# First pass of a fused decoder layer: weight splits on POOL, scale and shift on ScalarE, c loaded as one row

### What does this kernel compute?

```python
cs = jax.nn.silu(c)                                   # c: (1, 2048)
mod = cs @ ada_w + ada_b                              # 6 vectors of 2048: shift, scale, gate, twice
sh1, sc1, g1, sh2, sc2, g2 = jnp.split(mod, 6, axis=-1)
h = rms_norm(x, norm1_g) * (1 + sc1) + sh1            # x: (512, 2048)
u = h @ w_in + b_in                                   # 2048 -> 4096
a, gt = jnp.split(u, 2, axis=-1)
u = causal_depthwise_conv31(a * sigmoid(gt), w_dw) + b_dw
y = silu(layer_norm(u, ln_g, ln_b)) @ w_out + b_out
x = x + g1 * y
h = rms_norm(x, norm2_g) * (1 + sc2) + sh2
x = x + g2 * (square(relu(h @ w1)) @ w2)              # 2048 -> 8192 -> 2048
return rms_norm(x, final_g)
```

### Which lines change?

VectorE no longer makes `wlo` in the first pass: POOL makes all of units 0 to 9 there (it made unit 9 before). POOL's three small instructions for each chunk go; ScalarE makes scale and shift in two activations of 128 x 1. `c` is loaded as one row of 8 KB in place of 1 MiB, and four matmuls against a row of ones spread it over the partitions. The taps of the convolution (`w_dw`) are split from the parameter load and loaded behind `ada`. VectorE's order in the loop is changed, ScalarE's `split_hi` comes behind `h_first` of its chunk and not ahead of it, and TensorE takes the last unit's first chunk as soon as that is ready (`chunk_first`).

```diff
-            sp.dma_start(csb[:], c.partition_broadcast(P)).then_inc(c_in, 16)
+            sp.dma_start(csb[0:1, :], c.rearrange("(a n) -> a n", a=1)).then_inc(c_in, 16)
...
-            sp.dma_start(pr[:], par).then_inc(par_in, 16)
+            sp.dma_start(pr[:, 0:COL["w_dw"]], par[:, 0:COL["w_dw"]]).then_inc(par_in, 16)
...
             load_ada0(ADA0 - 1)
+            sp.dma_start(pr[:, COL["w_dw"]:NPAR], par[:, COL["w_dw"]:NPAR]).then_inc(taps_in, 16)
...
-            def outer_units(q, h0, order=range(8)):
+            def outer_units(q, h0, order=range(8), chunk_first=False):
...
                 pe.wait_ge(wlo_done, q + 8)
+                kks = (0, 1)
+                if chunk_first:
+                    pe.wait_ge(hhi_done, h0 + KC - 1)
+                    for o in range(8):
+                        high(o, 1, o, ch(hhi, KC - 2), False)
+                    pe.wait_ge(hlo_done, h0 + KC - 1)
+                    for o in range(8):
+                        high(o, 1, o, ch(hlo, KC - 2), False)
+                        low(o, 1, o, ch(hhi, KC - 2), False)
+                    kks = (1,)
                 pe.wait_ge(hlo_done, h0 + KC)
                 for n, o in enumerate(order):
-                    for kk in range(2):
+                    for kk in kks:
...
             pe.wait_ge(ones_set, 1)
+            pe.wait_ge(c_in, 16)
+            for n in range(D // T):
+                pe.matmul(ps[:, n, :], ones[0:1, :].to_broadcast([1, P]), csb[0:1, n * T:(n + 1) * T], start=True,
+                          stop=True, skip_group_check=True).then_inc(c_spread, 1)
...
-            outer_units(A0, 0)
+            outer_units(A0, 0, chunk_first=True)
...
-            act.wait_ge(c_in, 16)
-            act.activation(csb[:], csb[:], ACT.Silu).then_inc(cs_ready, 1)
+            act.wait_ge(c_spread, D // T)
+            for n in range(D // T):
+                act.activation(csb[:, n * T:(n + 1) * T], ps[:, n, :], ACT.Silu).then_inc(cs_ready, 1)
...
+            def scale_shift(k):
+
+                act.wait_ge(ada_used, 2 * k + 2)
+                act.activation(modb[:, 2 * k:2 * k + 1], mod[:, 2 * k:2 * k + 1], ACT.Identity,
+                               scale=col("norm1_g", k), bias=b1p[:, k:k + 1]).then_inc(small, 1)
+                act.activation(modb[:, 2 * k + 1:2 * k + 2], mod[:, 2 * k + 1:2 * k + 2], ACT.Identity,
+                               bias=col("ada_b", 2 * k + 1)).then_inc(small, 1)
...
-            h_first(0)
-            for k in range(1, KC):
+            act.wait_ge(par_in, 16)
+            act.wait_ge(small, 3)
+            for k in range(KC):
+                scale_shift(k)
+                h_first(k)
                 if k % 2:
                     split_hi((k + 1) // 2)
-                h_first(k)
...
-            for a in range(3):
-                ada_reduce(a)
+            ada_reduce(0)
+            ada_reduce(1)
+            dve.wait_ge(par_in, 16)
...
+            dve.tensor_tensor(b1p[:, 0:KC], b1p[:, 0:KC], col("norm1_g", 0, KC), ALU.mult).then_inc(small, 1)
+            ada_reduce(2)
             dve.wait_ge(stat_done, 1)
             variance(5)
             ada_reduce(3)
-            split_lo(0)
             dve.wait_ge(rstd_done, 1)
             scale_x(0)
             for k in range(KC):
-                if k < KC - 2:
-                    ada_reduce(2 * k + 4)
+                a = (4, ADA0, 6)[k] if k < 3 else 2 * k + 2
+                if a < ADA0:
+                    ada_reduce(a)
                 if k < KC - 1:
                     scale_x(k + 1)
-                if k < KC - 2:
-                    ada_reduce(2 * k + 5)
                 lo_part(k, k, h32[k % 2])
-                if k % 2:
-                    split_lo((k + 1) // 2)
+                if a < ADA0:
+                    ada_reduce(a + 1)
...
-            pool.wait_ge(small, 2)
-            for k in range(KC):
-                pool.wait_ge(ada_used, 2 * k + 2)
...
-            pool.wait_ge(wlo_done, A1 + 1)
-            split_lo(A1 + 1)
+            for q in range(A1 + 2):
+                split_lo(q)
```

More of the change, by code:

```diff
@@ L55 @@
 FIN_POOL = 11
-SMALL_G1 = 2 * KC + 4
+SMALL_G1 = 2 * KC + 5
 PARAMS = [("ada_b", ADA), ("norm1_g", KC), ("norm2_g", KC), ("final_g", KC), ("b_in", 2 * KC), ("b_dw", KC),
@@ L133, in trunk_kernel @@
         xr_in = [sem(f"xr_in{i}") for i in range(4)]
-        c_in, par_in = sem("c_in"), sem("par_in")
+        c_in, par_in, taps_in, c_spread = sem("c_in"), sem("par_in"), sem("taps_in"), sem("c_spread")
         raw_in = [sem(f"raw_in{i}") for i in range(RAW)]
@@ L149, in trunk_kernel @@
         small = sem("small")
-        mod_sum = sem("mod_sum")
         row_done = sem("row_done")
@@ L650, in _ @@
             preload(ACT.Sigmoid)
+            def scale_shift(k):
[4 more added lines that the diff above has]
+                               bias=col("ada_b", 2 * k + 1)).then_inc(small, 1)
             def h_first(k):
-                act.wait_ge(small, 2 * k + 4)
+                act.wait_ge(small, 2 * k + 5)
                 act.wait_ge(scaled_done, k + 1)
@@ L660, in h_first @@
                 h_hi(k, k, h32[k % 2])
-            h_first(0)
-            for k in range(1, KC):
+            act.wait_ge(par_in, 16)
[3 more added lines that the diff above has]
+                h_first(k)
                 if k % 2:
                     split_hi((k + 1) // 2)
-                h_first(k)
-            act.wait_ge(par_in, 16)
             def sigmoid(c, bank, n):
@@ L718, in _ @@
             sigmoid(3, 7, 3)
+            act.wait_ge(taps_in, 16)
             begin_sums(0)
@@ L898, in _ @@
             dve.memset(ones[:], 1.0).then_inc(ones_set, 1)
[L899 to L902, removed]
             def variance(bank):
@@ L938, in add_squares @@
                     dve.tensor_tensor(ssum[:], ssum[:], src[:], ALU.add).then_inc(done, 1)
-            dve.wait_ge(cs_ready, 1)
-            for a in range(3):
-                ada_reduce(a)
+            dve.wait_ge(cs_ready, D // T)
+            ada_reduce(0)
+            ada_reduce(1)
+            dve.wait_ge(par_in, 16)
+            dve.tensor_scalar(b1p[:, 0:KC], pr[:, COL["ada_b"]:COL["ada_b"] + 2 * KC:2], 1.0, None, ALU.add
+                              ).then_inc(small, 1)
+            dve.tensor_scalar(b1p[:, KC:2 * KC], col("ada_b", M_SC2, KC), 1.0, None, ALU.add).then_inc(small, 1)
+            dve.wait_ge(small, 2)
+            dve.tensor_tensor(b1p[:, 0:KC], b1p[:, 0:KC], col("norm1_g", 0, KC), ALU.mult).then_inc(small, 1)
+            ada_reduce(2)
             dve.wait_ge(stat_done, 1)
@@ L949, in _ @@
             for k in range(KC):
-                if k < KC - 2:
-                    ada_reduce(2 * k + 4)
+                a = (4, ADA0, 6)[k] if k < 3 else 2 * k + 2
+                if a < ADA0:
+                    ada_reduce(a)
                 if k < KC - 1:
                     scale_x(k + 1)
-                if k < KC - 2:
-                    ada_reduce(2 * k + 5)
                 lo_part(k, k, h32[k % 2])
-                if k % 2:
-                    split_lo((k + 1) // 2)
+                if a < ADA0:
+                    ada_reduce(a + 1)
             dve.wait_ge(hlo_done, KC)
-            n_small = 2 + 2 * KC
+            n_small = 3 + 2 * KC
             def glu(c, bank):
@@ L999, in _ @@
                 glu(c, 2 * c)
+            dve.wait_ge(taps_in, 16)
             dve.wait_ge(glu_done, 4)
@@ L1183, in hidden_block @@
                     split_lo(W2_0 + BLK + j + 2, 16 * b)
-            dve.wait_ge(cs_ready, 2)
+            dve.wait_ge(cs_ready, D // T + 1)
             for m in range(BLK):
@@ L1233, in split_lo @@
                 pool.wait_ge(whi_done, q + 1 + off)
-                pool.tensor_tensor(wlo[:, q % WS, :], raw[:, q % RAW, :], f(whi[:, q % WS, :]), ALU.subtract
+                pool.tensor_tensor(wlo[:, q % WS, :], raw_slot(q), f(whi[:, q % WS, :]), ALU.subtract
                                    ).then_inc(wlo_done, 1)
```

### What did one profiled run look like?

The page is one execution under the profiler, slowest core; times in us unless marked ns, Lnnn a source line. Parts: engine busy times, 40 slices in busy tenths (PEclk is TensorE's granted clock), DMA queues, the critical chain, the costliest instruction groups (busy, mean ns, idle before and its releaser), DMA issues.

```text
span 2044.8 us, 21628 instructions
## 1 busy us (share of the span) xinstructions
PE 1983.2 (97%) x8658; PEld 1622.4 (79%) x8658; DVE 1073.0 (52%) x1158; ACT 669.7 (33%) x715; POOL 322.8 (16%) x193
## 2 busy tenths in 40 slices
PE   6889999999999999999999999999999999999996
PEld 3668888868787888888888888888888888888885
DVE  5979999978797877233223323333332332233244
ACT  4335555444333331321231132133123213212333
POOL 3639999920000000000000000000000000000001
PEclk9999999989999999999999999999999999999998
DMA  9962222246796567222222222222222222222212
GB/s 397 399 239 95 91 103 103 83 174 236 303 407 235 211 256 293 83 102 103 90 95 103 97 88 103 103 83 102 103 87 98 103 103 82 103 103 83 101 62 82
DMA packets 46083, 300.72 MB, mean 147 GB/s; under 512 B 4704, under 2 KB 4704, under 8 KB 10976
## 3 DMA queue, kind: packets, MB, share of 16 engines
q1 hardware_dynamic: 46048, 300.29, 39.1%
HBM read 296.08 MB, written 4.19 MB: 147 GB/s over the span
## 4 chain that ended last, share of the span: by engine, by line
PE 89%; DVE 8%; ACT 1%; DMA 1%; issue 1%; SPq 0%; DVEq 0%; ACTq 0%
PE ps L396 58%; PE ps L401 29%; DVE adar L912 2%; DVE raw L912 2%; DVE wlo L929 1%; DVE hlo L918 1%; PE ps L475 1%; DMA adar<-ada 1%; PE ps L509 0%; DMA xb<-xT 0%; DVE quad L925 0%; DVE xb L1227 0%; PE ps L467 0%; ACT hhi L760 0%; ACT whi L616 0%
## 5 line engine op out<-in xcount | busy, mean ns | idle before, releaser
L396 PE MATMUL ps<-hlo,whi 128*128 128x512 f32 (+1 forms) x1792 | 653.9, 392 | 13.2 <-DVE hlo L918 13.2
L396 PE MATMUL ps<-hhi,whi 128*128 128x512 f32 (+1 forms) x1792 | 653.2, 391 | 11.1 <-ACT sig L774 4.8
L616 ACT ACTIVATE whi<-raw 128x2048 fp32r<-128x2048 f32 x176 | 336.4, 1911 | 656.2 <-PE ps L401 656.2
L401 PE MATMUL ps<-hhi,wlo 128*128 128x512 f32 (+1 forms) x1792 | 437.2, 390 | 0.0
L929 DVE TENSOR_TENSOR wlo<-raw,whi 128x2048 fp32r<-128x2048 f32 x151 | 346.0, 2291 | 120.2 <-ACT whi L616 120.2
L396 PEld LDWEIGHTS ps<-hlo,whi 128*128 128x128 f32 x1792 | 337.1, 189 | 87.6 <-issue 11.4
L396 PEld LDWEIGHTS ps<-hhi,whi 128*128 128x128 f32 x1792 | 338.3, 189 | 83.7 <-issue 7.9
L396 PE MATMUL ps<-dhi,whi 128*128 128x512 f32 x1024 | 397.0, 389 | 0.0
L396 PE MATMUL ps<-dlo,whi 128*128 128x512 f32 x1024 | 397.0, 389 | 0.0
L401 PEld LDWEIGHTS ps<-hhi,wlo 128*128 128x128 f32 x1792 | 338.0, 189 | 70.6
L1160 DVE SCALAR_TENSOR_TENSOR xb<-ps,modb,xb 128x512 f32<-128x512 f32 x128 | 90.4, 747 | 363.1 <-PE ps L401 353.3
(11 more groups left out here) (122 smaller groups left out, 828.6 us busy)
## 6 DMA issues: line engine op xcount, KB each, us to landing
raw<-w SPq DMA_DIRECT2D x176, 1024.0 KB, 4.8
raw<-ada SPq DMA_DIRECT2D x56, 1024.0 KB, 7.4
adar<-ada SPq DMA_DIRECT2D x40, 1024.0 KB, 7.2
xb<-xT SPq DMA_DIRECT2D x8, 1024.0 KB, 8.8
out<-xb SPq DMA_DIRECT2D x5, 512.0 KB, 4.2
out<-xb SPq DMA_DIRECT2D x6, 256.0 KB, 3.7
csb<-c SPq DMA_DIRECT2D x1, 1024.0 KB, 4.7
quad<-c SPq DMA_DIRECT2D x1, 1024.0 KB, 7.0
```

The costliest lines, as they stand in the source:

```text
L396: return pe.matmul(ps[:, bank, :], whi[:, slot, tile * P:(tile + 1) * P], x, start=first, stop=False, skip_group_check=True)
L401: return pe.matmul(ps[:, bank, :], wlo[:, slot, tile * P:(tile + 1) * P], x, start=False, stop=last, skip_group_check=True)
L616: act.activation(whi[:, q % WS, :], raw_slot(q), ACT.Copy).then_inc(whi_done, 1)
```

### How long did it take before?

| of the kernel before | value |
|---|---|
| median of 3 runs | 2047.59 us |
| the profiled execution's own time | 2046.6 us |
| its span in the profile | 2044.8 us |
| granted TensorE clock, mean | 0.987 |
| busy: PE, DVE, ACT, POOL | 97%, 52%, 33%, 16% |
| first pass, 40 to 120 us: DVE busy | 100% |
| first pass, 40 to 120 us: DMA share, rate in each 20 us | 0.98 to 1.01, 390 to 426 GB/s |
| the last 48 matmuls of the first pass | 135.6 to 149.5 us |

### What was predicted before the run?

The prediction took DVE to bound the first pass, whose end shifts the total. Start 0, loop +18.7 and tail -12 us made about +6 us, so 2053.5 us, range 2029 to 2063.

### Faster or slower?

The kernel needs nearly the same time, 0.46% more.

The changed kernel takes 2056.32 us, the median of 5 runs (2054.78 to 2057.82), against 2047.59 us (5 runs, 2046.66 to 2049.3): a ratio of 1.0046 with a 95% interval of 1.0035 to 1.0057, so 8.7 us more. The profiled execution took 2054.78 us, and its span is 2053.0 us.

The account below looks back on a forecast made before the run.

Parts of the forecast that it names:

- turn-taking of DVE and POOL: First pass: a POOL split was expected to hold up DVE for its own 4.6 us, not run beside it.
- Loop: First pass's loop: seven POOL splits at 4.63 us replace six DVE splits at 2.29 before the last reduction, +18.7 us.
- Start: Start of the first pass: statistics some 2 us earlier, but first split 2.3 us longer; nothing gained.
- the statistics come some 2 us earlier: Start of the first pass: the claimed gain of some 2 us, set against the longer first split.
- The other half of the term: Start of the first pass: the first split takes 2.3 us longer on POOL.
- End of the pass: After the last reduction: `hlo` about 3 us behind instead of 8.7, 24 matmuls of 6 to 8 us; -12 us.
- Sum: Start, loop and tail of the first pass together: about +6 us, giving 2053.5 us.
- The way to the other side: First pass: POOL delays DVE little, DMA becomes the limit, pass ends 20 to 24 us earlier, about 2025 us; faster 0.35.

### Why was the prediction right?

The forecast was slower, 2053.5 us with a range of 2029 to 2063, by turn-taking of DVE and POOL in the first pass; measured were 2056.32 us, where the kernel before took 2047.59 us. **The main cause is shown: each POOL split, reading two tensors from SBUF, holds a DVE instruction that reads two tensors from SBUF for some 4.4 us, where DVE's own split took 2.2 us from start to start.** With the splits alone put back on DVE the kernel took 2038.62 us, 17.7 us less; with POOL only writing zeros at the same places, 2028.04 us. The range was so wide that it held a gain too; what the runs bear out is the mechanism. That the sum came so near is in part luck, as the terms show.

- **That the two engines take turns** was read from the kernel before, where POOL's instructions on 128 x 1 elements lasted up to 2.25 us, and those of 2.25 us ended with a DVE instruction. After the change it is the other way round as well: reductions of 2.28 us last 6.69 us behind a POOL split. The Trainium skill, "SBUF — State Buffer", section "Who interferes with whom", has the two contend when DVE has two SBUF inputs and POOL reads SBUF, not when POOL only writes. The trace agrees on both: 6.69 us beside a reading split, 2.29 us beside a memset. No run has POOL reading one tensor alone. That DVE's inputs matter shows in the kernel with the splits on DVE: from 147.84 us a POOL split ran for 4.64 us beside DVE's convolution, whose instructions read one large tensor from SBUF and one from PSUM, and none of these lasted over 0.74 us.
- **Loop, forecast +18.7 us.** From the first `x * rstd` to the end of the last reduction of `ada` it is 110.9 us, and was 91.5: +19.4. Seven holds of 4.41 us are 30.9 us, in place of six DVE splits of 2.2 us: +17.7. The rest is one `x * rstd` and two `hlo`, 0.6 us each, which the new order of DVE's work puts ahead of the last reduction. With the splits on DVE the same stretch takes 95.5 us, so 15.4 us are the price of POOL over DVE; the other 4.0 us come from the new order, with one split more and these three. The forecast took 4.63 us for a hold and left the three out. These two misses nearly cancelled.
- **Start, forecast 0.** This is the step that failed: "the statistics come some 2 us earlier". They came 2.5 us later (1.7 to 2.0 us later in three other kernels with the same start). The forecast counted the 1 MiB that is no longer loaded, and not what takes its place: 7.2 us of matmuls and four activations, behind which ScalarE starts the squares of `x`. With the broadcast load put back alone, the loop started 2.2 us earlier. The other half of the term held: the first split cost some 2.2 us more on POOL. The first `x * rstd` ended 4.6 us later in all.
- **End of the pass, forecast -12 us.** It is 8.6 us from the last reduction to the next weight unit, and was 22.7: -14.1. The last `hlo` ended 2.8 us behind the reduction (8.7 before), as forecast, and the 24 matmuls took 5.7 us, a little under the 6 to 8 assumed, where 48 had taken 13.9. About 5.4 us of these 8.2 are the 24 matmuls fewer at 0.23 us. Most of the rest is the clock: before, TensorE stood idle for 4.2 us and began the 48 at a granted clock of 0.50 (1.2 GHz), some 0.43 us apart until 141.2 us; after, it was granted 1.00 throughout. With early chunk and ScalarE's order undone together, the kernel took 2071.33 us.
- **Sum.** 4.6 + 19.4 - 14.1 = +9.9 us, which is the shift of the next weight unit's start, 149.5 to 159.4 us; the forecast had about +6. The start was 4.6 us worse and the end 2.1 us better than forecast, so these misses cancelled in part. The times differ by 8.7 us, and the spans of the two profiled executions by 8.2. What lies between was not traced; the five runs of the changed kernel lie 3 us apart.
- **The way to the other side** was that POOL delays DVE little: then DMA would be the limit and the time about 2025 us. The condition wasn't met, but with POOL only writing it was, and the time was 2028.04 us with loads at 427 GB/s. TensorE was as full as DMA there (20.0 of 20 us from 80 to 100 us), so DMA alone is not shown to be the limit.

So the change holds a gain and a loss. Without the move to POOL it made the kernel faster by 8.8 us (2038.62 us, against 2047.39 us for the kernel before beside it).

### What carries over to other kernels?

Before work is moved from a full VectorE to POOL, count the SBUF inputs on both sides. Where both read two tensors from SBUF, as here, the moved work still takes VectorE's time, and at POOL's pace. An instruction whose mean time grows between two profiles with no idle time in front of it is a sign of this. A small load that needs a spread should be priced by the spread (here 7.2 us on TensorE and 2.1 us on ScalarE) and by what queues behind it, and not by the bytes saved.

### What did the runs show of the hardware?

- Waiting for the other engine counts as busy time in both records: 6.68 us of a 2.28 us reduction, 6.08 us of a 4.63 us split. DVE showed 100% busy from 40 to 140 us, while six holds of 4.4 us, some 26 us, lie in that stretch.
- A POOL memset of 128 x 2048 elements took 1.81 us beside a DVE reduction of 2.29 us, with no delay to the reduction; all sixteen such memsets took 1.80 to 1.82 us.
- A POOL split took 4.64 us beside DVE instructions with one large SBUF input and one from PSUM, and held none of them (at most 0.74 us each).
- Four matmuls of one row, 512 columns each, in float32 took 7.2 us in all at a granted clock of 1.00, shown as eight.
- Matmuls of 128 x 512 started 0.43 us apart at a granted clock of 0.50, behind 4.2 us of idle TensorE, and 0.23 us apart at 0.99 to 1.00.
